# K_b and V_b projected in the first pass over x, with both halves of x in one matmul, and an earlier rstd

### Which function is being tuned?

```python
h = rms_norm(x, norm_mix)
proj = h @ w_in + b_in
q_a, k_c, v_c, k_s, v_s, k_w, v_w, g_a, q_b, k_b, v_b = split_columns(proj)
o_a = nsa_attention(q_a, k_c, v_c, k_s, v_s, k_w, v_w, sigmoid(g_a), ...)  # 16 heads, 3 branches
o_b = swa_sink_attention(q_b, k_b, v_b, sinks, ...)                        # 16 heads, window 128
x = x + concatenate([o_a, o_b]) @ w_out
h = rms_norm(x, norm_ffn)
x = x + (silu(h @ w_gate) * (h @ w_up)) @ w_down
return rms_norm(x, norm_final)
```

### Which lines change?

- The b units go from the second pass into the first. K_B and V_B get a PSUM bank each (6 and 7). One matmul multiplies the high half of the weights with both halves of x (2 x 192 columns side by side), and a second multiplies the low half of the weights with the high half of x. DVE adds the two stretches of 192 columns when the tile is taken out.
- rstd is made during the last part of the first pass, and tiles 1, 2 and 0 are taken out there, ahead of the split of the first unit of the second pass on DVE. Tile 0 is copied out first, since its bank is used for the sum of squares.
- Banks, the order of turned V tiles and some places in memory are changed; Q's halves get banks 6 and 7; the gate unit comes before the last kv unit.
- The load of the attention bias is put into the stream ahead of the first output weights instead of the eleventh.

```diff
@@ -137,6 +137,13 @@
         unit("kv", 0, part)
         if part == 1:
             steps.append(("save_table", 0))
+        if part == 3:
+            steps.append(("copy_first", 0))
+        if part:
+            unit("b", part - 1)
+        if part == 3:
+            steps.append(("spread", 0))
+            steps.extend([("kv_out", n) for n in (1, 2, 0)])
         unit("kv", 1, part)
         if part == 0:
             steps.append(("tables", 0))
@@ -145,19 +152,18 @@
         steps.append(("own", part))
         if part == 1:
             steps.append(("expand_bias", 0))
-        if part == 2:
-            steps.append(("spread", 0))
-    steps.extend([("kv_out", n) for n in (0, 1, 2, 3, 4, 5)])
+    steps.append(("turn_rstd", 0))
+    steps.extend([("kv_out", n) for n in (3, 4, 5)])
+    unit("b", 3)
+    steps.extend([("kv_out", n) for n in (K_B, V_B)])
 
     unit("kv", 2, 0)
-    steps.append(("turn_rstd", 0))
     unit("kv", 3, 0)
-    unit("b", 0)
+    steps.append(("turn_v", 0))
     for part in range(4):
         unit("q", 0, part)
     unit("kv", 2, 1)
     unit("kv", 3, 1)
-    unit("b", 1)
     steps.append(("blocks", 0))
     for part in range(4, 8):
         unit("q", 0, part)
@@ -165,22 +171,20 @@
     unit("kv", 2, 2)
     steps.append(("q_turn", 0))
     unit("kv", 3, 2)
-    unit("b", 2)
     steps.append(("blocks", 1))
     for part in range(4):
         unit("q", 1, part)
     steps.append(("load_bias_b", 0))
     unit("kv", 2, 3)
-    unit("b", 3)
     steps.extend([("kv_out", n) for n in (V_S, V_S + 1, K_W)])
     for part in range(4, 8):
         unit("q", 1, part)
+    unit("gate", 0)
+    steps.extend([("q_scale", 1), ("gate_scale", 0)])
     unit("kv", 3, 3)
-    steps.extend([("q_scale", 1), ("kv_out", K_B), ("turn_v", 0), ("kv_out", V_B), ("turn_v", 1), ("q_turn", 1),
-                  ("hidden", 0), ("kv_out", K_W + 1), ("kv_out", V_W), ("turn_v", 2),
-                  ("kv_out", V_W + 1)])
-    unit("gate", 0)
-    steps.extend([("gate_scale", 0), ("turn_v", 3), ("hidden", 1), ("gate_fold", 0), ("turn_v", 4),
+    steps.extend([("turn_v", 1), ("turn_v", 2), ("q_turn", 1), ("gate_fold", 0),
+                  ("hidden", 0), ("kv_out", K_W + 1), ("kv_out", V_W), ("turn_v", 3),
+                  ("kv_out", V_W + 1), ("hidden", 1), ("turn_v", 4),
                   ("turn_hidden", 0), ("compressed", 0), ("turn_hidden", 1), ("compressed", 1)])
 
     todo = list(range(KT))
@@ -218,7 +222,7 @@
 KV_RANK = {n: i + 1 for i, n in enumerate(KV_ORDER)}
 KV_LAST_UNIT = {n: UNIT_AT[("kv", n // KV_GROUP, KT // UNIT_KT - 1) if n < K_B else ("b", B_UNITS - 1)] + 1
                 for n in range(KV_TILES)}
-V_TILES = [V_S, V_S + 1, V_B, V_W, V_W + 1]
+V_TILES = [V_B, V_S, V_S + 1, V_W, V_W + 1]
 
 
 def splits_after():
@@ -234,7 +238,7 @@
 
 
 BIAS_USES = [LAST_Y[5 + 2 * n] for n in range(2)]
-BIAS_UNIT, LAST_IN_OUT, OWN_UNIT = 10, 9, ("ff", 1, 7)
+BIAS_UNIT, LAST_IN_OUT, OWN_UNIT = 0, 9, ("ff", 1, 7)
 
 
 def stream():
@@ -279,7 +283,7 @@
 
 def last_unit_of(part):
 
-    return max(UNIT_AT["kv", 2, part], UNIT_AT["kv", 3, part], UNIT_AT["b", part])
+    return max(UNIT_AT["kv", 2, part], UNIT_AT["kv", 3, part])
 
 
 KV_C_PLACE = RING
@@ -299,12 +303,13 @@
            KV_C_PLACE: step_at("blocks", 1) + 2,
            **{place: step_at("unit", last_unit_of(0)) + 0.6 for place in HEAD_PLACES},
            TURNED_PLACE: step_at("unit", last_unit_of(2)) + 0.6,
-           **{place: KV_END + 0.6 for place in W_PLACES + [PROB_PLACE, OUT_PLACE]},
+           **{place: KV_END + 0.6 for place in W_PLACES + [PROB_PLACE]},
+           OUT_PLACE: step_at("unit", UNIT_AT["kv", 2, 3]) + 0.6,
            V_PLACES[0]: ATTENTION, V_PLACES[1]: ATTENTION + 0.1,
            **{place: step_at("hidden", 1) + 1 + 0.1 * i for i, place in enumerate(BLOCK_PLACES)},
            **{place: step_at("attend", ATT_STEPS - 1) + 2 + 0.1 * i for i, place in enumerate(PROB_PLACES)},
            BIAS_B_PLACE: step_at("attend", N_SWA // 2) + 1}
-CLOSED_AT = {TABLE_PLACE: step_at("turn_v", 0), Q_PLACE: step_at("q_scale", 0), **{place: step_at("hidden", 0) + 0.2 for place in HEAD_PLACES},
+CLOSED_AT = {TABLE_PLACE: step_at("turn_v", 1), Q_PLACE: step_at("q_scale", 0), **{place: step_at("hidden", 0) + 0.2 for place in HEAD_PLACES},
              TURNED_PLACE: ATTENTION, PROB_PLACE: ATTENTION, OUT_PLACE: step_at("unit", UNIT_AT["out", LAST_IN_OUT]) + 0.2}
 
 
@@ -409,8 +414,8 @@
 
         X_AT = KEYS_END + 384
         X_SIZE = 2 * UNIT_KT * SEQ
-        x_hi = [place(f"x_hi{i}", [P, UNIT_KT, SEQ], X_AT + X_SIZE * i, F32R) for i in range(4)]
-        x_lo = [place(f"x_lo{i}", [P, UNIT_KT, SEQ], X_AT + X_SIZE * i + UNIT_KT * SEQ, F32R) for i in range(4)]
+        x_parts = [place(f"x_parts{i}", [P, 2, UNIT_KT, SEQ], X_AT + X_SIZE * i, F32R) for i in range(4)]
+        x_hi, x_lo = ([x[:, half, :, :] for x in x_parts] for half in range(2))
         for i, at in enumerate(HEAD_PLACES):
             raw_extra[at] = place(f"raw_x{i}", [P, UNIT], X_AT + UNIT * i)
         blocks = [place(f"blocks{i}", [P, KT, NSA_KV, N_CMP], X_AT + X_SIZE + UNIT * i) for i in range(2)]
@@ -483,9 +488,9 @@
             return n, [(t, min(P, n - P * t)) for t in range(-(-n // P))]
 
         TABLE_COLS = [(0, BANK, 6, 0), (BANK, TAB_NSA, 7, 0), (TAB_NSA, TAB, 7, P)]
-        V_BANK = [6, 7, 6, 7, 2]
-        Q_BANK, Q_TURN_BANK, GATE_BANK, RSTD_BANK = [5, 5], [5, 5], 1, 5
-        HIDDEN_BANK = [0, 5]
+        V_BANK = [7, 6, 1, 6, 1]
+        Q_BANK, Q_TURN_BANK, GATE_BANK, RSTD_BANK, SUM_BANK = [6, 7], [6, 7], 2, 0, 0
+        HIDDEN_BANK = [0, 7]
         TURN_BANK = [4, 3]
         SCORE_BANK, PROB_BANK, VALUE_BANK, OUT_BANK = [0, 1], [2, 3], [6, 7], [4, 5]
         X2_TURN_BANK, X2_SUM_BANK = [6, 7], 0
@@ -493,7 +498,7 @@
         DOWN_BANK, Y_SUM_BANK = [0, 1], 6
 
         def kv_bank(n):
-            return [0, 1, 2, 3, 4, 5, 6, 7, 0, 1, 2, 3, 4, 4][n]
+            return [0, 1, 2, 3, 4, 5, 1, 2, 0, 3, 4, 5, 6, 7][n]
 
         def bias_ready(x):
 
@@ -512,8 +517,7 @@
 
         def kv_cell(n):
 
-            at = 256 if n == V_B else 0
-            return banks[kv_bank(n)][:, at:at + kv_cols(n)]
+            return banks[kv_bank(n)][:, 0:kv_cols(n)]
 
         def kv_tile(n):
             if n < K_S:
@@ -542,6 +546,7 @@
         FIRST_PIECES = [(tiles, slice(KV_GROUP * P * tiles[0], KV_GROUP * P * (tiles[-1] + 1)))
                         for tiles in (range(0, 1), range(1, 2), range(2, 4))]
         hi_done, lo_done, unit_done = (sem(n) for n in ("hi_done", "lo_done", "unit_done"))
+        first_copied = sem("first_copied")
         kv_scaled, kv_biased = sem("kv_scaled"), sem("kv_biased")
         v_turned, v_copied = sem("v_turned"), sem("v_copied")
         q_scaled, q_turned, q_made = sem("q_scaled"), sem("q_turned"), sem("q_made")
@@ -569,7 +574,8 @@
 
         parts_free = (unit_done, SPLIT_UNITS[-1] + 1)
         LATE_FREE = {KV_C_PLACE: [(blocks_made, 2)], TABLE_PLACE: [], Q_PLACE: [],
-                     TURNED_PLACE: [x_free(2)], PROB_PLACE: [parts_free], OUT_PLACE: [parts_free],
+                     TURNED_PLACE: [x_free(2)], PROB_PLACE: [parts_free],
+                     OUT_PLACE: [(unit_done, UNIT_AT["kv", 2, 3] + 1)],
                      **{at: [x_free(0)] for at in HEAD_PLACES},
                      **{at: [parts_free] for at in W_PLACES},
                      V_PLACES[0]: [(q_turned, 2), (gate_summed, 1), (unit_done, UNIT_AT["gate", 0] + 1)],
@@ -651,6 +657,8 @@
                     pool.wait_ge(*arrived(("bias", q // 2)))
                 for i in (2 * q, 2 * q + 1):
                     nc.gpsimd.tensor_tensor(bias[:, i, :], bias[:, i, :], C("mask_k"), ALU.add).then_inc(masks_added, 1)
+                if q == 0:
+                    pool.wait_ge(*x_free(3))
                 pool.wait_ge(masks_added, N_SWA + 4 * q + 2)
                 for i in (2 * q, 2 * q + 1):
                     nc.gpsimd.tensor_tensor(bias_c[:, i, :], bias[:, i, CMP_LEN - 1:SEQ:CMP_STRIDE], C("mask_c"),
@@ -765,7 +773,7 @@
                     act.wait_ge(mean_made, 1)
                     nc.scalar.activation(v_t[:, 0, :], rstd_bc[:, :], ACT.Sqrt).then_inc(root_made, 1)
                 elif step == "kv_out":
-                    if n == 0:
+                    if n == KV_ORDER[0]:
                         act.wait_ge(vec_in, 16)
                     act.wait_ge(kv_scaled, KV_RANK[n])
                     t = kv_tile(n)
@@ -990,23 +998,36 @@
                 elif step == "spread":
 
                     dve.wait_ge(squares_summed, 1)
-                    nc.vector.tensor_scalar(rstd_bc[:, :], banks[7][:, :], 1.0 / D_MODEL, RMS_EPS, ALU.mult, ALU.add)\
+                    nc.vector.tensor_scalar(rstd_bc[:, :], banks[SUM_BANK][:, :], 1.0 / D_MODEL, RMS_EPS, ALU.mult, ALU.add)\
                       .then_inc(mean_made, 1)
                     dve.wait_ge(mean_made, 1)
                     dve.wait_ge(root_made, 1)
```

(69 more changed lines are left out.)

### What did one profiled run look like?

The page is one execution under the profiler, slowest core; times in us unless marked ns, Lnnn a source line. Parts: engine busy times, 40 slices in busy tenths (PEclk is TensorE's granted clock), DMA queues, the critical chain, the costliest instruction groups (busy, mean ns, idle before and its releaser), DMA issues.

```text
span 664.4 us, 6114 instructions; the slowest of 8 cores (656.4 to 664.4 us)
## 1 busy us (share of the span) xinstructions
PE 525.4 (79%) x2528; PEld 254.4 (38%) x2528; DVE 137.6 (21%) x277; ACT 119.6 (18%) x235; POOL 14.5 (2%) x28
## 2 busy tenths in 40 slices
PE   3799999999997799999998666666666666665663
PEld 2678886866686335543332111111111111111111
DVE  2665642165312734420000000000000000000002
ACT  4444231211224635421000000000000100000001
POOL 0000000000202300000000000000000000000000
PEclk9899999999999699999999999999999999999999
DMA  7999976688999999699999999999999999999991
GB/s 207 341 322 270 246 229 196 222 270 239 296 334 336 345 306 312 237 312 345 342 340 342 321 344 334 351 341 334 346 342 339 340 343 336 342 338 341 346 337 74
DMA packets 31960, 203.32 MB, mean 306 GB/s; under 512 B 3595, under 2 KB 4875, under 8 KB 9788
## 3 DMA queue, kind: packets, MB, share of 16 engines
q1 hardware_dynamic: 29756, 199.99, 90.3%
q10 hardware_dynamic: 2176, 2.94, 2.2%
HBM read 202.34 MB, written 2.67 MB: 309 GB/s over the span
## 4 chain that ended last, share of the span: by engine, by line
DMA 50%; PE 45%; POOL 1%; DVE 1%; ACT 1%; issue 0%; SPq 0%; DVEq 0%
PE bank L1108 43%; DMA raw_prob<-w_ff 10%; DMA raw<-w_ff 10%; DMA raw_x<-w_down 5%; DMA raw<-w_down 5%; DMA raw_block<-w_down 5%; DMA raw_prob<-w_down 5%; DMA raw_kv_c<-w_down 5%; DMA bias<-bias_scratch 2%; DMA raw<-w_kv 2%; PE bank L1254 2%; POOL bias L653 1%; DMA raw<-x_t 1%; ACT prob L708 0%; DVE w_lo L882 0%
## 5 line engine op out<-in xcount | busy, mean ns | idle before, releaser
L1108 PE MATMUL bank<-x_lo,w_hi 128*128 128x512 f32 (+1 forms) x224 | 86.5, 386 | 13.7 <-DVE w_lo L916 10.4
L1108 PE MATMUL bank<-raw,x_g 128*64 128x512 f32 x320 | 74.6, 600 | 25.9 <-DMA raw<-w_ff 25.9
L1108 PE MATMUL bank<-x_hi,w_lo 128*128 128x512 f32 (+1 forms) x224 | 84.9, 379 | 0.0
L1108 PE MATMUL bank<-x_hi,w_hi 128*128 128x512 f32 (+1 forms) x224 | 84.7, 378 | 0.0
L1108 PE MATMUL bank<-raw,h_act 128*64 128x512 f32 x160 | 38.7, 605 | 23.1 <-DMA raw<-w_down 23.1
L1108 PEld LDWEIGHTS bank<-x_lo,w_hi 128*128 128x128 f32 x224 | 43.1, 192 | 26.2 <-DVE w_lo L916 10.9
L1080 DVE TENSOR_TENSOR h_act<-silu,bank 128x256 f32<-128x256 f32 x11 | 4.6, 421 | 223.1 <-ACT silu L846 223.1
L1108 PEld LDWEIGHTS bank<-raw,x_g 128*64 128x64 f32 x320 | 20.8, 136 | 76.1 <-DMA raw<-w_ff 43.7
L1108 PEld LDWEIGHTS bank<-x_hi,w_lo 128*128 128x128 f32 x224 | 43.1, 192 | 7.9 <-issue 0.2
L1108 PEld LDWEIGHTS bank<-x_hi,w_hi 128*128 128x128 f32 x224 | 42.9, 192 | 8.0
L882 DVE TENSOR_TENSOR w_lo<-raw,w_hi 128x1536 fp32r<-128x1536 f32 (+1 forms) x14 | 23.5, 1681 | 53.0 <-ACT w_hi L671 53.0
(11 more groups left out here) (184 smaller groups left out, 505.0 us busy)
## 6 DMA issues: line engine op xcount, KB each, us to landing
raw<-w_ff SPq DMA_DIRECT2D x40, 1024.0 KB, 33.5
raw<-w_down SPq DMA_DIRECT2D x20, 1024.0 KB, 33.9
raw<-w_q SPq DMA_DIRECT2D x14, 1024.0 KB, 11.9
raw_prob<-w_ff SPq DMA_DIRECT2D x13, 1024.0 KB, 33.5
raw<-w_out SPq DMA_DIRECT2D x10, 1024.0 KB, 16.9
raw<-w_kv SPq DMA_DIRECT2D x12, 768.0 KB, 15.2
raw_v<-w_ff SPq DMA_DIRECT2D x8, 1024.0 KB, 30.0
raw_x<-w_ff SPq DMA_DIRECT2D x8, 1024.0 KB, 32.2
```

The costliest lines, as they stand in the source:

```text
L1108: return nc.tensor.matmul(dst, lhs, rhs, start=start, stop=stop, skip_group_check=True)
```

### How fast was the old version?

| | before |
|---|---|
| time, median of 3 runs | 666.41 us (664.96 to 701.46) |
| profiled execution, its time | 666.2 us |
| span of its slowest core | 664.4 us |
| spans of the 8 cores | 656.4 to 664.4 us |
| granted TensorE clock, mean of each core | 0.971 to 0.986 |
| busy PE, DVE, ACT, POOL | 525.4, 137.6, 119.6, 14.5 us |
| bytes moved by DMA | 203.32 MB, mean 306 GB/s |
| the chain of waits | DMA 50%, PE 45% |

### What was predicted before the run?

The prediction took the last half to be bound by the weight stream; 7 us of DMA idling won, less 2 to 3 for the longer first pass, gave about 4 to 5 us: 662 us, 80% between 655 and 668.

### Did it help?

The kernel now needs 1.4% more time.

The change makes the kernel slower: the ratio to the kernel before is 1.0138 (95% interval 1.0091 to 1.0186), some 9 us. The median of all five executions is 679.49 us (672.9 to 708.42). It holds two, of 690.9 and 708.42 us, in which a die had a lowered clock; every ratio here leaves such executions out, and every window of a single core is of one with an undisturbed clock, so the ratio and not the difference of the medians is the effect.

A forecast was written before the change was run, and what follows sets the result against it.

The forecast's parts named there:

- That the end follows DMA idle time before 300 us: Last half, bound by the weight stream: the change counts only as far as it removes DMA idle time from the first 300 us.
- this way to the other side: Longer first pass idles the DMA by 10 us that later stages, already at 1.00, can't return; then 671 us.
- The gain on TensorE: b units' products: 64 instead of 96, half of them 384 wide, 9 us instead of 10.6, 1.6 us less.
- The waits in the first pass: First pass, short units: 0.5 to 1 us at three, about 2 us where rstd and three tiles precede a split.
- The delay of attention's preparation: Before attention: its preparation ends 2 to 4 us later than before.
- The bias load as the gate of attention: Start of attention: with the load issued earlier, bias and masks are ready before attention, which ends about 8 us earlier.
- The gain of DMA: Later idling while buffers wait for attention: 4 us from 270 to 280, about 3 us in the 40 us before.
- what the longer first pass would cost: Loads of the second pass start some microseconds later, which takes 2 to 3 us off the 7 us gain.

### Why was the prediction wrong?

**The main cause.** The kernel lost 1.4%, some 9 us, since TensorE was made late in the first pass over x. The four b units (the projections of K_B and V_B) were put among kv units of 8 us. A weight unit is split into halves on ScalarE and DVE, into one of two pairs of buffers, and the split can start only when the unit before last has ended. It takes 3.3 us and a b unit covers 2.2 us of it. Twice this made PE wait 1.18 us; a third time, with a copy of tile 0 behind the split, 1.87 us; and after the early rstd and three tiles on DVE, 3.16 us (on four of the cores; 1.57 to 1.89 us on the other four). With buffers of their own for three b units, and the tiles taken out after the split, 2.4 of these 7.4 us were left, and the kernel took 0.9981 (0.9949 to 1.0013) of the time before. The order of units and loads was that of the changed kernel. Attention's first scores came at 217.0 us, as in the kernel before, and not at 223.5 us.

**That the end follows DMA idle time before 300 us: right.** From 300 to 600 us the weight stream is saturated in both kernels (shares of 0.99 to 1.00), with the same 203.32 MB in all. The mean DMA share over 60 to 300 us fell from 0.87 to 0.83, 10 us of idle time, and the time rose by 9 us. The prediction named this way to the other side, at 671 us, but as the less likely one.

**The gain on TensorE: right.** 1.6 us less was forecast for the wider matmul; the distances between starts give 1.6 us.

**The waits in the first pass: right in kind, the sum short.** 0.5 to 1 us at three places and about 2 us at a fourth were forecast, some 4 us; 1.18, 1.18, 1.87 and 3.16 were measured on the slowest core. Left out was that the sum of squares has to wait for a copy that DVE makes behind a split, and that the clock falls once behind these waits. The window just behind the wait of 3.16 us, on the slowest core of the changed kernel (us, busy PE, PEld, DVE, ACT, POOL, granted clock, DMA share, GB/s):

```profile
106.00:109.00 3.00, 3.00 (x8) 2.44 (x9) 2.14 (x5) 2.02 (x4) 0.00 (x0) 0.59 0.66 223
```

From 106 to 112 us 19 matmuls start where 26 fit at 0.227 us, a further 1.6 us lost. With a wait of 1.45 us at the same place, in the run with buffers of their own, the clock stayed at 1.00. But the length of the wait doesn't settle it: on cores 0, 1, 2 and 7 the clock fell already behind the wait of 1.87 us (0.59 and 0.56 from 88 to 92 us on core 0), which on the other four was followed by 1.00, and it stayed at 1.00 behind their last wait. So each core had one such fall: over 84 to 112 us the granted clock is 0.94 on all eight, 28 x 0.06 = 1.7 us. The Trainium skill, "TensorE: Matmul & The Clock Gate", section "What's actually happening", tells of two clock levels, with the low one the default that activity releases. By that, the trace agrees: the granted clock of 0.59 is mostly the 1.2 GHz level, and it was at 2.4 GHz again, a granted clock of 1.00, from 112 us on, while PE was kept busy.

**The delay of attention's preparation: mis-sized.** 2 to 4 us were forecast; on the same core the last kv unit ended 8.8 us later (200.58 against 191.74 us) or 10.3 us (203.65 against 193.32). The terms are 7.4 us of waits, 1.6 us of clock and 1.1 us for the gate unit, which now stands ahead of that unit, less the 1.6 us won on TensorE: 8.5 us. In the mean of the 8 cores the delay is 8.4 us.

**The bias load as the gate of attention: wrong, and this turned the sign.** The forecast took 8 us off attention, since the load landed only at 211 us, TensorE was busy 4.7 of the 10 us from 210 us on, and its clock then fell to 0.55. But before, the first scores came only at 215.29 us, held back by the compressed keys and values, and the first scores that use this bias came at 225.96 us, when GpSimd had added the last mask to it at 221.95 us. So no scores waited for the load. The timeline of PE in the kernel before (start, duration, what, in brackets the idle time before it with its releaser):

```profile
213.54 1.08 PE L1108 MATMUL bank<-vecs,hid_t 128*31 128x64 f32 x16 [0.47 <-ACT hid_t L804]
215.29 0.60 PE L1108 MATMUL bank<-kb_t,q_t 64*128 64x192 f32 x4 [0.67 <-ACT vc_tok L811]
216.85 0.59 PE L1108 MATMUL bank<-kb_t,q_t 64*128 64x192 f32 x4 [0.97 <-DVE stat_min L939]
```

These first scores belong to the window heads, which use another bias, ready since 175.30 us. The chain of waits of that kernel does lead from the bias load over GpSimd to an operation of DVE at 221.43 us, but this operation too needs only the bias of the window heads: by the code, the masks of both are counted in one semaphore, and the profile names the operation that raised it last.

What the late load did cost is another thing. While GpSimd adds the masks, operations of DVE take longer. The same kind of operation, on one element per partition, in the kernel before (GpSimd busy) and in the changed kernel (GpSimd done at 212.37 us):

```profile
219.31 1.05 DVE L950 TENSOR_TENSOR stat_sum<-stat_sum,stat_sink 128x1 f32<-128x1 f32 x1
229.61 0.15 DVE L958 TENSOR_TENSOR stat_sum<-stat_sum,stat_sink 128x1 f32<-128x1 f32 x1
```

In the changed kernel, with the load long done, the same short chains and the same fall of the clock stay: 6.2 us busy of 10, then a clock of 0.50. From the first scores to the end of attention it took 300.85 - 226.03 = 74.8 us against 290.66 - 215.29 = 75.4 us, on the slowest core of each. In the mean of the 8 cores, the early load did shorten the first stretch, from the first scores to the first scores of the other heads, from 10.2 to 8.8 us; from there to the first addition of x it took 64.8 us instead of 62.7. Why this second part was longer was not tested. With the bias load alone put back the two parts took 10.8 and 63.4 us, attention ended 0.9 us later, and the kernel stayed at 1.0152 (1.0058 to 1.0245) of the time before.

**The gain of DMA: not there.** The 7 us of idle DMA in the 50 us before 280 were to go, as attention would end 8 us earlier. It ended 10.2 us later (300.85 us against 290.66, on the slowest core of each; 7.3 us in the mean of the 8 cores). Of the idle time some did go (a share of 0.94 from 240 to 300 us against 0.89, 3 us), which I read as the loads being further behind by then; no run separates it. For what the longer first pass would cost, 2 to 3 us were forecast; it was in fact 13 us from 100 to 130 (0.29 against 0.71) and 7 us from 170 to 200 (0.74 against 0.98), of which some 7 us came back from 60 to 100 (0.94 against 0.84) and from 130 to 170 (0.87 against 0.79). A load that has to wait for the first part of x to be used up was issued at 121.8 us instead of 106.4 (mean of the 8 cores), and the idle time from 100 to 130 us lies ahead of it. With buffers of their own for the b units it was issued at 115.2 us. When the kernel before was given 10.9 us more of matmuls in the first pass and nothing else, it lost 8.3 us (ratio 1.0124, 1.0051 to 1.0196): a microsecond of PE there costs 0.76 us at the end (0.3 to 1.2 by the interval), though the DMA and not PE bounds the last half.

What stays open: how much of the 9 us each of the four waits cost. With the tiles alone taken out later, the last wait fell by 1.7 us, and the one comparable time, 670.1 us, is too few to give a price. The price of 0.76 us doesn't add up to the whole either. The run with buffers of their own took 5.0 us of waits and 1.6 us of low clock off the slowest core of the changed kernel and gave back about 10 us. The added matmuls put attention's first scores off by 10.5 us and the changed kernel by 6.5 us, for the same loss. The intervals of the ratios are wide, so whether this is a real difference is not known. The waits were also not taken away in full (2.4 us stayed), so whether the new order would win with none is not known; it was not tried.

### What carries over to other kernels?

Where work is prepared into two alternating buffers, compare the time to prepare one item with the time of the item in front of it, not with the mean: a short item between long ones uncovers the preparation of the next. Here, buffers of its own for the short item, with work on the same engine moved behind the preparation, gave the time back. A kernel whose last half is bound by a saturated stream still pays for a late compute engine early on, since the engine frees the buffers; the price can be measured by giving the engine more work that nothing uses. Before a late load is called a gate, look at what else the first instruction behind it waits for, and when that would be ready; and where several producers raise one semaphore, read from the code which count a wait needs, as the profile names the last to raise it.

### What did the runs show of the hardware?

A product in fp32r of 192 columns started every 0.11 us and one of 512 every 0.227 us, so 192 columns cost more than their share of 0.085 us; joining two of them into 384 columns and leaving one took 0.28 us instead of 0.33. PE idle for 3.16 us ahead of a unit was followed by a granted clock of 0.59 for 3 us; 1.45 us at the same place was followed by 1.00. But the same wait of 1.87 us, in the same execution, was followed by a fall of the clock on four cores (0.59 and 0.56 on one of them, over 4 us) and by 1.00 on the other four. So here the length of one wait didn't tell whether the clock would fall. Over 84 to 112 us all eight had a granted clock of 0.94. An addition on DVE of one element per partition took 0.15 us, and up to 1.05 us while GpSimd was adding masks; with the masks done before attention, as in the changed kernel, all of these took 0.15 us.
